# First chunks tile by tile, layer boundary reordered, first gather from its own indices, a weight split inside the scan

### Which function is being tuned?

```python
def mixer_block(h, w_in, ...):                 # h: (B, S, 1024)
    u = h @ w_in                               # 2592 mixer columns, then 4 x 1024 gate columns
    (qa, ka, va, ub, qc, kc, vc, qd, kd, vd, rd, zlr, gates) = split(u)
    oa = global_attention(axial_rope(rmsnorm(qa)), axial_rope(rmsnorm(ka)), va)
    ob = conv_module(ub, ...)                  # 31 taps, layer norm, silu
    oc = window_attention(rope(qc), rope(kc), vc, sink)
    od = gla_mixer(qd, kd, vd, rd, zlr, ...)   # chunked scan, both directions
    gates = sigmoid(gates.reshape(B, S, 4, 1024))
    return sum(gates[:, :, i] * (o @ w_branch[i]) for i, o in enumerate((oa, ob, oc, od))) @ w_out

def expert_choice_ffn(h, w_router, wg, wu, wd):
    aff = softmax(h @ w_router)                # N x 16
    gate, idx = top_k(aff.T, cap)              # each expert takes its cap = N / 8 best rows
    xe = h[idx]
    hid = silu(xe @ wg) * (xe @ wu)
    ye = (hid @ wd) * gate[..., None]
    return zeros_like(h).at[idx].add(ye)

def trunk(x, p, weights):
    for i in range(2):
        x = x + mixer_block(rmsnorm(x, norm_mix[i]), ...)
        x = x + expert_choice_ffn(rmsnorm(x, norm_ffn[i]), ...)
        x = x + sigmoid(rmsnorm(x, norm_ple[i]) @ w_ple_gate[i]) * (p[i] @ w_ple_proj[i])
    return rmsnorm(x, norm_final)
```

### What does the change do?

1. `F_UNITS`: gate pieces leave units 2, 6, 10, 14 of attention and go to units 44 to 47; the convolution taps go with them.
2. The first chunk of the input projection and that of the per-layer gate run tiles 3, 4, 5 one by one, like 0, 1, 2; the evictions and weight splits on ScalarE and VectorE are put in the matching order.
3. At the end of a layer, the splits and norms that prepare the next layer are reordered on ScalarE, VectorE and TensorE.
4. The first gather reads its indices from `idxT` and not from a copy; `s_idx` is raised after the first of three small copies; the expert weight loads from the 12th on wait for that gather; four of the products `p_product` move behind the top-k.
5. The split of the first gate weight after the scan (`gate_lo(l, F_GLB)`) moves into the scan, after its third round.

```diff
--- before.py
+++ after.py
@@ -77,7 +77,7 @@
 
 
 NTAP = 8
-F_UNITS = [n for n in range(44) if n >= 16 or n % 2 == 0]
+F_UNITS = [n for n in range(48) if n >= 16 or n % 4 == 0]
 
 
 T_N0, T_G, T_P, T_N1 = 0, 12, 24, 30
@@ -627,6 +627,7 @@
                 sp.wait_ge(s_rt, l * NT + NT)
                 for s in range(4, RAW):
                     expert(0, s)
+                sp.wait_ge(s_ga, l * (17 * 16) + 16)
                 for s in range(RING, ES):
                     sp.wait_ge(s_lo, l * SPL + (S_E + s - RING + 1 + RAW))
                     expert(0, s)
@@ -764,10 +765,8 @@
                 for t in range(NT):
                     wait(s_h2[t], l * 16 + 16)
                 wait(s_idx, l + 1)
-                nc.gpsimd.tensor_copy(idx_g[:], idxT[:, 0:1])
-                pool.drain()
                 pool.indirect_dma_start(out=xe[:], out_offset=None, in_=h2_d,
-                                        in_offset=bass.IndirectOffsetOnAxis(ap=idx_g[:, 0:1], axis=0)).then_inc(s_ga, 16)
+                                        in_offset=bass.IndirectOffsetOnAxis(ap=idxT[:, 0:1], axis=0)).then_inc(s_ga, 16)
                 with pool.Fori(0, NE) as e:
                     nc.gpsimd.tensor_copy(idx_s[:], idxT[:, bass.ds(e, 1)])
 
@@ -911,6 +910,7 @@
                 u_out(l, 0, 0)
                 norm_hi(l, T_N0, 4)
                 u_out(l, 0, 1)
+                u_out(l, 0, 2)
                 norm_hi(l, T_N0, 5)
 
 
@@ -919,11 +919,11 @@
                     hi(l * SPL + ck * 4 + n, ck * 4 + n, 2 * CW, R_W)
 
                 for ck in range(5):
+                    for t in range(3, 5) if ck == 0 else ():
+                        u_out(l, ck, t)
                     for n in range(3):
                         hi_w(ck + 1, n)
-                        if ck == 0 and n == 0:
-                            u_out(l, 0, 2)
-                    for t in range(3 if ck == 0 else 0, NT):
+                    for t in range(5 if ck == 0 else 0, NT):
                         u_out(l, ck, t)
                     hi_w(ck + 1, 3)
                     if ck == 1:
@@ -1184,12 +1184,11 @@
 
                     hi_part(l * SPL + (S_P + n), n, 1024, l * LAND[n] + ((R_E[n] + 32) * 16 + 16))
 
-                for t in range(3):
+                for t in range(NT - 1):
                     gate(0, t)
                 for n in range(4, 7):
                     p_gate_hi(n)
-                for t in range(3, NT):
-                    gate(0, t)
+                gate(0, NT - 1)
                 p_gate_hi(7)
                 for t in range(3):
                     gate(1, t)
@@ -1208,19 +1207,23 @@
                     root(t)
                 gate(1, 3)
                 gate(1, 4)
-                for t in range(2):
-                    if not last:
-                        norm_hi(l + 1, T_N0, t)
-                for t in range(2, 4):
-                    squared(t)
-                if not last:
+                if last:
+                    for t in range(2, 4):
+                        squared(t)
+                    gate(1, 5)
+                    for t in range(2, 4):
+                        root(t)
+                else:
+                    norm_hi(l + 1, T_N0, 0)
+                    squared(2)
+                    root(2)
                     for n in range(3):
                         w_hi(l + 1, n)
-                gate(1, 5)
-                for t in range(2, 4):
-                    root(t)
-                if not last:
+                    gate(1, 5)
+                    norm_hi(l + 1, T_N0, 1)
                     w_hi(l + 1, 3)
+                    squared(3)
+                    root(3)
             for t in range(4, NT):
                 squared(t)
                 root(t)
@@ -1519,8 +1522,9 @@
                                                        dec[:, c // 2, 2 * k + c % 2:2 * k + c % 2 + 1],
                                                        kvs[:, c, k, :], ALU.mult, ALU.add)
                     dve.drain()
+                    if r == 3:
+                        gate_lo(l, F_GLB)
                 dve.drain().then_inc(s_scan, 1)
-                gate_lo(l, F_GLB)
 
                 for n in range(NT + 1):
                     m = n - 1
@@ -1666,9 +1670,9 @@
                 dve.drain().then_inc(s_pick, 1)
                 dve.wait_ge(s_pickt, l + 1)
                 V.tensor_copy(idxT[:, 0:NE], PS[0:CAP, 0, 0:NE])
+                dve.drain().then_inc(s_idx, 1)
                 V.tensor_copy(idxT[:, NE:NE + 1], PS[0:CAP, 0, 0:1])
                 V.tensor_copy(gateT[:], PS[0:CAP, 0, NE:2 * NE])
-                dve.drain().then_inc(s_idx, 1)
 
                 for n in range(4):
                     lo(l * SPL + (S_E + n), n, 1024, RING)
@@ -1712,12 +1716,11 @@
                     r = rows[:, t, c * 512:(c + 1) * 512]
                     V.tensor_tensor(r, r, gsig[:, t, :], ALU.add).then_inc(s_ed, 1)
 
-                for t in range(3):
+                for t in range(NT - 1):
                     gated(0, t)
                 for n in range(4, 7):
                     lo(l * SPL + (S_P + n), n, 1024)
-                for t in range(3, NT):
-                    gated(0, t)
+                gated(0, NT - 1)
                 lo(l * SPL + (S_P + 7), 7, 1024)
                 for t in range(3):
                     gated(1, t)
@@ -1734,14 +1737,17 @@
                 next_norm(1)
                 gated(1, 3)
                 gated(1, 4)
-                if not last:
+                if last:
+                    gated(1, 5)
+                    next_norm(2)
+                else:
                     norm_lo(l + 1, T_N0, 0)
+                    w_lo(l + 1, 0)
+                    next_norm(2)
+                    for n in range(1, 3):
+                        w_lo(l + 1, n)
+                    gated(1, 5)
                     norm_lo(l + 1, T_N0, 1)
-                    for n in range(3):
-                        w_lo(l + 1, n)
-                gated(1, 5)
-                next_norm(2)
-                if not last:
                     w_lo(l + 1, 3)
                 next_norm(3)
             next_norm(4)
@@ -1830,13 +1836,11 @@
                 def u_free(t):
                     return (s_ea, l * AAPL + (t + 1))
 
-                for t in range(3):
+                for t in range(NT):
                     pe.wait_ge(*normed(l, T_N0, t))
-                    chunk(l * SPL, CW, u_free, [t], False)
-                    norm_t(l, 0, T_N0, t + 2, xnb[:, t % 2, :])
-                norm_t(l, 0, T_N0, 5, xnb[:, 1, :])
-                pe.wait_ge(*normed(l, T_N0, 5))
-                chunk(l * SPL, CW, u_free, [3, 4, 5])
+                    chunk(l * SPL, CW, u_free, [t], t == NT - 1)
+                    if t + 2 < NT:
+                        norm_t(l, 0, T_N0, t + 2, xnb[:, t % 2, :])
                 for ck in range(1, NCH):
                     chunk(l * SPL + 4 * ck, CW, lambda t: (s_ea, l * AAPL + (ck * 6 + t + 1)))
 
@@ -2163,12 +2167,14 @@
                     b, o = (3, t) if t < 4 else (2, t - 4)
                     mm = nc.tensor.transpose(PS[0:NE, b, o * 128:(o + 1) * 128], lg[:, t, :], ident)
                 mm.then_inc(s_aft, 1)
-                for n in range(4, 12):
+                for n in range(4, 8):
                     p_product(n)
                 wait_alone(pe, s_pick, l + 1)
                 for n in range(2):
                     mm = nc.tensor.transpose(PS[0:CAP, 0, n * NE:(n + 1) * NE], pick[:, n, :], ident[0:NE, 0:NE])
                 mm.then_inc(s_pickt, 1)
+                for n in range(8, 12):
+                    p_product(n)
 
                 pe.wait_ge(s_ga, l * (17 * 16) + 16)
                 pe.wait_ge(s_idx, l + 1)
@@ -2215,20 +2221,19 @@
 
                 for t in range(2):
                     norm_t(l, 2, T_N2, t, xnb[:, t, :])
-                for t in range(3):
+                for t in range(NT):
                     pe.wait_ge(*normed(l, T_N2, t))
-                    chunk(l * SPL + S_P, 512, g_free(0), [t], False)
-                    norm_t(l, 2, T_N2, t + 2, xnb[:, t % 2, :])
-                norm_t(l, 2, T_N2, 5, xnb[:, 1, :])
-                pe.wait_ge(*normed(l, T_N2, 5))
-                chunk(l * SPL + S_P, 512, g_free(0), [3, 4, 5])
+                    chunk(l * SPL + S_P, 512, g_free(0), [t], t == NT - 1)
+                    if t + 2 < NT:
+                        norm_t(l, 2, T_N2, t + 2, xnb[:, t % 2, :])
                 chunk(l * SPL + (S_P + 4), 512, g_free(1), [0, 1, 2], False)
                 chunk(l * SPL + (S_P + 4), 512, g_free(1), [3], False)
                 chunk(l * SPL + (S_P + 4), 512, g_free(1), [4], False)
                 if l < DEPTH - 1:
-                    for t in range(2):
-                        norm_t(l + 1, 0, T_N0, t, xnb[:, t, :])
+                    norm_t(l + 1, 0, T_N0, 0, xnb[:, 0, :])
                 chunk(l * SPL + (S_P + 4), 512, g_free(1), [5])
+                if l < DEPTH - 1:
```

(1 more changed line is left out.)

### What does the profiler show before the change?

How to read it: one execution, slowest core, us unless ns; L and a number is a source line. 1 busy time by engine, 2 the same in 40 slices (tenths; PEclk the granted TensorE clock), 3 DMA queues, 4 the chain that set the end, 5 groups by cost and what they waited for, 6 DMA issues and landing times.

```text
span 2971.5 us, 44399 instructions
## 1 busy us (share of the span) xinstructions
PE 2837.5 (95%) x15324; PEld 2292.2 (77%) x15324; DVE 1970.8 (66%) x2562; ACT 1686.1 (57%) x2340; POOL 326.5 (11%) x304
## 2 busy tenths in 40 slices
PE   7999999999989999998999999999997999999988
PEld 6998988888856666665789989878886666666656
DVE  4138873457578888887541488543664888888874
ACT  3224346234468888887432233452433888888873
POOL 1022000015010000100010300000331011100100
PEclk9999999999989999999999999999998999999989
DMA  5113122146489999999331222221655999999981
GB/s 173 48 41 88 56 70 75 56 142 232 177 274 374 374 374 374 374 373 351 108 96 31 66 63 75 63 75 49 195 174 211 331 374 370 375 373 371 374 297 50
DMA packets 374924, 605.31 MB, mean 204 GB/s; under 512 B 19952, under 2 KB 140496, under 8 KB 374672
## 3 DMA queue, kind: packets, MB, share of 16 engines
q1 hardware_dynamic: 362720, 563.29, 54.4%
q0 software_dynamic: 12080, 40.32, 5.3%
HBM read 546.91 MB, written 56.62 MB: 203 GB/s over the span
## 4 chain that ended last, share of the span: by engine, by line
PE 68%; issue 10%; ACT 10%; DVE 7%; DMA 3%; DVEq 1%; ACTq 0%; SPq 0%; POOLq 0%; POOL 0%
PE PS L1811 15%; PE PS L1782 15%; PE PS L1784 14%; PE PS L1783 14%; ACT whi L808 5%; PE PS L1762 3%; DVE wlo L1239 2%; ACT L1145 1%; ACT L808 1%; PE PS L1908 1%; PE PS L2037 1%; ACT ye L1157 1%; PE PS L2127 1%; DVE flo L1244 1%; PE PS L2015 1%
## 5 line engine op out<-in xcount | busy, mean ns | idle before, releaser
L1239 DVE TENSOR_TENSOR wlo<-raw,whi 128x1024 fp32r<-128x1024 f32 (+2 forms) x872 | 1023.9, 1216 | 418.9 <-ACT whi L808 409.9
L808 ACT ACTIVATE whi<-raw 128x1024 fp32r<-128x1024 f32 (+2 forms) x872 | 885.0, 1044 | 338.1 <-PE PS L1784 307.9
L1811 PE MATMUL PS<-hT,fhi 128*128 128x512 f32 (+1 forms) x2048 | 455.8, 345 | 6.7 <-DVE flo L1244 6.4
L1782 PE MATMUL PS<-whi,xeT 128*96 128x512 f32 x1024 | 411.8, 402 | 12.6 <-DVE wlo L1239 10.0
L1784 PE MATMUL PS<-whi,xeT 128*96 128x512 f32 x1024 | 405.3, 396 | 0.0
L1783 PE MATMUL PS<-wlo,xeT 128*96 128x512 f32 x1024 | 403.2, 394 | 0.0
L1782 PE MATMUL PS<-whi,hT 128*128 128x432 f32 (+1 forms) x960 | 362.8, 378 | 10.9 <-DVE hT L1249 5.9
L1811 PEld LDWEIGHTS PS<-hT,fhi 128*128 128x128 f32 x2048 | 319.0, 190 | 53.2 <-DVE flo L1244 7.2
L1783 PE MATMUL PS<-wlo,hT 128*128 128x432 f32 (+1 forms) x960 | 358.6, 374 | 0.0
L1784 PE MATMUL PS<-whi,hT 128*128 128x432 f32 (+1 forms) x960 | 358.4, 373 | 0.0
L1811 PE MATMUL PS<-hT,flo 128*128 128x512 f32 (+1 forms) x1024 | 266.1, 341 | 0.0
(11 more groups left out here) (279 smaller groups left out, 3756.6 us busy)
## 6 DMA issues: line engine op xcount, KB each, us to landing
raw<-in_w_gate_e SPq DMA_DIRECT2D x256, 512.0 KB, 10.3
raw<-in_w_up_e SPq DMA_DIRECT2D x256, 512.0 KB, 10.5
raw<-in_w_down_e SPq DMA_DIRECT2D x256, 512.0 KB, 10.3
raw<-in_w_in SPq DMA_DIRECT2D x64, 512.0 KB, 4.3
raw<-in_w_in SPq DMA_DIRECT2D x48, 432.0 KB, 3.5
gate_logits<-raw SPq DMA_DIRECT2D x32, 384.0 KB, 2.7
gate_logits<-fout SPq DMA_DIRECT2D x32, 384.0 KB, 2.7
gates<-gate_logits SPq DMA_DIRECT2D x32, 384.0 KB, 5.8
```

The lines of the kernel that those rows point to most:

```text
L808: A(whi[slot % SPLIT][:, 0:w], raw[slot][:, 0:w], ACT.Copy).then_inc(s_hi, 1)
L1239: V.tensor_tensor(wlo[j % SPLIT][:, 0:w], raw[j % slots][:, 0:w], whi[j % SPLIT][:, 0:w].bitcast(F32), ALU.subtract).then_inc(s_lo, 1)
L1782: nc.tensor.matmul(out, x[0], w[0], start=first, stop=False)
L1811: m = nc.tensor.matmul(PS[:, bb, 0:(t1 - t0) * 128], w[wn], x[xn](t0, t1), start=first and p == 0, stop=last and p == 2)
```

### What were the times without the change?

| | before |
|---|---|
| median of 3 runs | 2975.06 us (2969.04 to 2976.68) |
| the profiled execution | 2973.31 us, span 2971.5 us |
| TensorE matmul busy | 2837.5 us (95%) |
| VectorE busy | 1970.8 us (66%) |
| ScalarE busy | 1686.1 us (57%) |
| GpSimd busy | 326.5 us (11%) |
| mean granted TensorE clock | 0.979 |
| HBM traffic | 203 GB/s over the span |

### What happened to the run time?

The kernel now needs 1.4% less time.

The changed kernel takes 2931.3 us (median of 4 runs, 2929.6 to 2932.0). The kernel before took 2974.4 us in the runs beside it; the ratio is 0.9859 with a 95% interval of 0.9845 to 0.9872, so 38 to 46 us were saved.

A forecast was written before the change was run, and what follows sets the result against it. TensorE, busy for 95% of the span, was taken to bound the kernel. Gather 8, layer norms 8, scan 5, attention 6 and layer boundary 1 sum to 28 us: 2975 to 2947 us, range 2935 to 2962.

The forecast's parts named there:

- The bound: Whole kernel: TensorE bounds it, busy for 95% of the span, and pauses only where the change acts.
- The first chunks: Layer norms: with six tiles run one by one, a pause of about 2 us goes in four places, 8 us.
- The boundary's microsecond: Boundary between the layers: the change there gives a microsecond.
- Attention: Attention units: gate work in the last four fills waits for P and low clock; net 3 us a layer, 6 in all.
- The scan: Scan: the 6.4 us wait for flo goes when its split runs inside the scan; taken as 5 us.
- The gather: Gather, both layers: rows some 5 us earlier, ScalarE's two splits take part back; 4 us a layer, 8 in all.
- The way to the other side: First sixteen attention units lose clock, expert stage runs 5 us short per layer; ends near 2986 us; slower given 0.03.

### Why was the prediction right in direction and too small?

The main cause of the measured 39 to 43 us is that TensorE no longer stands still before tile 3 of the four first chunks (those of the input projection and of the per-layer gate, in both layers), since tiles 3, 4 and 5 now come one by one. With that pause alone put back into the changed kernel, and nothing else, the kernel took 2949.2 us in place of 2931.3: 17.8 us, the largest single share, of which 10.2 are the four pauses themselves and most of the rest is half clock granted after them. The new order of attention's gate pieces, alone in the kernel before, brought 8.5 us, and the weight split inside the scan, alone, 9.2.

- **The bound** was said to be TensorE, which "pauses only where the change acts". The first half held: 26.7 us of the 41.4 between the two profiles are pauses, and the other 14.7 us are TensorE's own busy time, with the same number of matmuls. The second did not: 107 us of pauses are left in the changed kernel, 40.6 of them waits for rows to transpose that are as long as before.
- **The first chunks: the step that failed.** The forecast priced one pause in each of the four first chunks at about 2 us, 8 us in all, and one more for the layer boundary. With the new first chunks and the new layer boundary alone in the kernel before, it took 19.0 us less by the medians (11 to 23 by the interval). Each pause was 1.07 + 1.48 = 2.54 us, so 10.2; the 2 us were read from a window that began after the first half microsecond of the pause. What was left out is the clock: a pause was counted as its own length, although a granted clock of 0.79 and 0.86 stood in the two windows from 40 to 60 us of the kernel before, right behind it. With the pause put back, 5.1 us of pauses across the layer boundary came with 17 us at half clock and cost 13.6 us. The Trainium skill, on the page "TensorE: Matmul & The Clock Gate", section "HAM oscillation — how this bites in real kernels", counts the loss from a throttled stretch as half of its length; the trace agrees, with 8.5 us for 17.
- **The boundary's microsecond.** The wait of 2.0 us for the first transposes of the next layer went, and the wait for the split weights behind it grew from 1.4 to 2.1 us. About one microsecond was right.
- **Attention** was given 6 us net: waits for `P` filled, a window at 0.56 of full speed restored, less a deduction for the units that lose gate pieces (`P` is what ScalarE writes for TensorE in each unit). It brought 8.5 us alone (4 to 12), 10.3 by where TensorE stood in the two profiles. The mechanism was right and the sizes were not: TensorE's idle time there fell by 1.4 us a layer, so the waits gave about 3 us and not 6, and most of the gain was the 10 us at half clock at the end of each layer's attention, which the forecast counted too low.
- **The scan** was given 5 us, less than the 6.4 us of its waits for a split gate weight, as a margin. With the split moved alone the waits went and the kernel took 9.2 us less (5 to 11). In the profile of the kernel before half clock of about 7 and 3 us stood behind the two waits, but the mean granted clock of the ten runs with the split moved is no higher than before (0.9805 and 0.9804). Why more than 6.4 us came is therefore open; 6.4 lies inside the interval.
- **The gather** was given 8 us and brought about 2 by position. The rows came 4.6 us earlier in layer 0, near the 5 that were forecast. But ScalarE had the last product to evict and two weights to split first, and came to the rows 2.6 us after TensorE had begun to transpose them; the forecast named this and priced it at 1 us a layer. With the four products moved back ahead of the top-k's end the changed kernel took 2931.6 us, no difference: the splits then come early, but GpSimd's issue of the gather takes 2.3 us longer.
- **The way to the other side**, in which the first attention units pause and lose clock and the expert stage runs short of weights, did not happen. The first 24 attention units became 7.3 us shorter in each layer, the clock stayed up in them, and the experts took 567.5 us in both kernels in layer 0 and 1.0 us more in layer 1.

The errors cancel in part, which is luck. By position in the two profiles three terms were too small, by 10, 4 and 5 us, and the gather was too large by 6; had the gather brought its 8 us, the forecast would have been further off. The parts run alone sum to 19.0 + 8.5 + 9.2 = 36.7 us of the 39.0 by the medians, which leaves 2.3 for the gather. It was not run alone, and the intervals of the three parts are wider than that.

### What carries over to other kernels?

A pause of TensorE has two prices: its length, which the waits show, and the half clock behind it, which only the granted clock of the next windows shows; where that clock is below 1, half of the time at half clock can go with the pause, though not in every execution. To take a pause away, give TensorE one more independent tile to do before the operand that it waits for, and check that the weight slots it now holds longer are free again in time. When a wait vanishes from the list, look for what has grown in its place before its whole length is booked as a gain.

### What did the runs show of the hardware?

**The same pause is not always followed by half clock.** The pair of waits of 1.07 and 1.48 us, with 1.2 us of transposes between them, occurs four times in each run that has it. In the profile of the kernel before half clock followed one of the four, and so it did in those of the two kernels that had only attention's gate pieces moved, or only the split inside the scan; in the changed kernel with the pause put back, it followed three.

**Part of the start is another wait.** From the first weight matmul to the first gate weight TensorE took, with the old first chunk, 186.2 us (kernel before), 181.5 (only attention's pieces moved) and 177.1 us (only the split moved into the scan), and with the new one 175.7 (changed kernel), 175.5 (only the first chunks and the layer boundary new) and 179.3 us (changed kernel with the four products moved back). What sorts them is the wait for the first split weights, in the same order 3.6, 3.9, 0.4, 2.4, 2.3 and 3.8 us: 6.8, 3.4 and 3.4 us at half clock followed the three that were over 3 us, and none the others. With these waits, the pause of 2.5 us and half of the time at half clock taken off, all six come to 173 to 174 us. What makes that wait longer or shorter is open.

**The spread of the kernel before goes with its granted clock.** Of its 32 runs beside the experiments the four fastest, 2961 to 2964 us, had a mean granted clock of 0.983 or 0.984, and the four slowest, 2974 to 2976 us, of 0.979 or 0.980. A difference of 0.004 is 12 us of full-speed time over this span, as much as the times differ. The four runs each of the changed kernel and of the one with only the first chunks and the boundary new lie within 2.4 and 2.7 us; with the four products moved back one of the four was 4 us above the others.

**Half clock also comes without a pause.** In the kernel with only the split moved into the scan, half clock began at 547 us behind 10 us in which TensorE was busy all the time and waited for nothing; the changed kernel has 3.4 us of it at 619 us in the same way. Right before both it ran matmuls of 64 columns.

**GpSimd's issue of a gather is slower while VectorE splits weights.** It took 2.55 us beside two splits (the changed kernel) and 4.82 us beside four (the four products moved back), and ended 0.85 us after VectorE's last split in both. The Trainium skill, on the page "SBUF — State Buffer", section "Who interferes with whom", says that a VectorE instruction with both inputs in SBUF contends with a GpSimd instruction that reads SBUF. The two runs agree with that. But in the kernel before, where GpSimd read a copy of the indices, the issue took 1.54 us during the same splits, and its copy took 1.18 us where such copies before the later gathers took 0.18 to 1.18 us; so which of GpSimd's reads waits for what stays open.

**The gather alone in the queues.** From the end of its issue to the use of the rows it took 6.9 us in the kernel before, with weight loads of 512 KB issued just ahead of it and beside it, 3.3 us with the loads held back and TensorE waiting (the four products moved back), and 3.5 us in the changed kernel, where TensorE had work until just then. Holding the loads back did not starve the experts: from the first expert matmul to the last they took 567.5 us with and without it in layer 0.
